# A decoder layer on eight cores: weight chunks issued two ahead, and the second LayerNorm's statistics taken another way

## The chip, the cores and the metric

The kernel runs on the 8 cores of one Trainium2 chip, in float32. Every core runs the same program on 32 of the 256 positions. The metric is the device time in microseconds of the slowest core. The cores exchange nothing.

## The reference

One post-norm layer with model width D = 1024, 256 positions and one batch:

```python
proj = x @ w_in                                   # q, k, v, lru branch, lru gate: 5 x 512 columns
attn = moba_attention(q, k, v)                    # 8 heads of 64, causal, ALiBi; one block of 256 keys
xr   = causal_depthwise_conv(xr, conv_w, conv_b)  # 4 taps
lru  = rg_lru(xr, ...) * gelu(gr)                 # scan over the positions
mix  = concatenate([attn, lru]) @ w_out
x    = layer_norm(ALPHA * x + mix, ln1_g, ln1_b)  # ALPHA = 2 ** 0.25
h    = square(relu(x @ w_up + b_up))              # 1024 -> 4096
h    = h @ w_down + b_down                        # 4096 -> 1024
x    = layer_norm(ALPHA * x + h, ln2_g, ln2_b)    # mean and variance over the 1024 columns
```

The weights are 2.5 M, 1 M, 4 M and 4 M numbers, 46 MB. Each core reads all of them.

## The kernel before

**Weights.** They stand in DRAM as 46 chunks of 128 partitions x 2048 numbers (1 MB). Chunks 0 to 9 are w_in, 10 to 13 w_out, 14 to 29 w_up, 30 to 45 w_down (`w_dn`). A ring of 17 chunk slots in SBUF takes them in this order. SP issues every transfer (L184 to L204). Ahead of chunk n it waits until chunk n - 17 has been used (`used`, L194), so up to 17 chunks can be asked for at a time. A chunk in slot s counts up `slot_in[s]` by 16 when it has landed, one for each DMA engine; `arrived(n)` is that wait. The last chunk goes in four pieces (L198), of 1024, 512, 256 and 256 columns, each with a semaphore of its own (`last_in`). The second half of it (row tile 31) is laid out so that these pieces hold columns 0 to 127, 128 to 191 and 192 to 255 of all four column groups (`LAST`).

**Layout of the rows.** The 32 positions of a core are held four times over the 128 partitions: partition group g (32 partitions) holds columns 256 g to 256 g + 255. So a row of the model is spread over four partition groups, and a mean over it takes a product with `mean_w`, a matrix that adds the four groups and divides by D.

**Down projection.** `down(f)` (L404) handles row tile f of 32: the 128 hidden rows in `h_t` against 1024 columns of weights, as four matmuls of 32 x 256 that go to the four partition groups of one PSUM bank. In float32 each is recorded as two. Two row tiles share a chunk, and the first of them waits for it. `start_from_residual` (L425) has filled the bank with the residual plus bias, less its row mean, ahead of it. Behind some row tiles `keep_busy` (L434) transposes the identity into an unused bank; `WARM` says how many times behind which row tile.

**Second LayerNorm.** Behind the last matmul, DVE takes bn_stats and bn_aggr over the 256 columns of each partition (L680, L682), forms mean and second moment, TensorE adds them over the four groups (L458), DVE copies them and forms the variance (L687, L689) and scales (L691), ACT takes the square root (L534), and DVE the reciprocal and the output `y` (L694, L697). SP stores it (L204).

**Order of the work.** Each engine's order is the order of the code; semaphores join them. ACT and DVE have nothing to do between the evictions of `h_t` and `res2` and the second LayerNorm.

## Time and profile before

| | us |
|---|---|
| median of two runs | 162.88 (161.81 to 163.95) |
| the profiled run | 162.43 |
| its span, slowest core (6) | 160.7 |
| spans of the other cores | 158.0 to 159.9 |

The span goes from a core's first instruction to its last. TensorE is busy for 119.2 us of it, DVE for 32.2, ACT for 29.6. TensorE's busy time is no measure of its load, since matmuls are pipelined and its clock has two levels: a granted clock of 1.00 is 2.4 GHz, 0.50 is 1.2 GHz. "DMA share" is the mean busy share of the core's 16 DMA engines. In a timeline, the second column is how long a merged row of instructions lasts, and the brackets give the idle time ahead of it and what ended it.

### The profile page before, as it was taken

How to read it: one execution, taken by the hardware profiler on the slowest of the kernel's cores; microseconds unless marked ns; L12 is line 12 of the kernel's file. 1: busy time of each engine (PE TensorE's matmuls, PEld its weight loads, DVE VectorE, ACT ScalarE, POOL GpSimd, SP SyncE). 2: the span in 40 equal slices, each digit the busy share in tenths (PEclk: the TensorE clock that was granted, in tenths of full speed). 3: DMA queues.
4: the chain of work that ended last, by engine and by line, in shares of the span. 5: the costliest groups of instructions: out<-in, count | busy, mean ns of one | idle time of the engine just before them, and what ended most of it. 6: DMA issues, size and time to landing. Idle time of an engine off the chain costs nothing.

```text
span 160.7 us, 2081 instructions; the slowest of 8 cores (158.0 to 160.7 us)
## 1 busy us (share of the span) xinstructions
PE 119.2 (74%) x897; PEld 63.7 (40%) x897; DVE 32.2 (20%) x89; ACT 29.6 (18%) x56; POOL 6.1 (4%) x22
## 2 busy tenths in 40 slices
PE   0009999999999899999489983667824674549970
PEld 0008868478888543466222220012311211213440
DVE  0007049920030486202410210012000000000023
ACT  3000020510699716162200010000100000000000
POOL 7000610000000000000000000000000000000000
PEclk9999999959999999999956999555795555865697
DMA  3999999999999999999999999999999999999700
GB/s 120 243 294 305 350 341 343 334 353 316 347 359 332 343 322 353 359 330 332 355 320 341 322 312 322 330 359 332 330 343 330 359 357 330 330 353 319 247 13 33
DMA packets 7649, 49.87 MB, mean 310 GB/s; under 512 B 980, under 2 KB 1364, under 8 KB 1748
## 3 DMA queue, kind: packets, MB, share of 16 engines
q1 hardware_dynamic: 7640, 49.74, 92.8%
q8 instruction: 7, 0.11, 0.3%
q14 instruction: 2, 0.02, 0.0%
HBM read 49.60 MB, written 0.13 MB: 309 GB/s over the span
## 4 chain that ended last, share of the span: by engine, by line
PE 47%; DMA 45%; SPq 3%; DVE 2%; issue 1%; ACT 0%
DMA ring<-w_dn_dram 21%; PE bank L259 20%; DMA ring<-w_up_dram 18%; PE bank L325 9%; DMA xt<-xt_dram 7%; PE bank L417 4%; SPq L200 3%; PE bank L252 3%; PE bank L437 2%; PE bank L305 2%; PE bank L372 2%; PE bank L292 2%; PE bank L394 1%; PE bank L359 1%; PE bank L339 1%
## 5 line engine op out<-in xcount | busy, mean ns | idle before, releaser
L259 PE MATMUL bank<-xt,ring 128*128 128x256 f32 x128 | 31.9, 412 | 11.8 <-DMA xt<-xt_dram 11.8
L417 PE MATMUL bank<-ring,decay 128*32 128x256 f32 (+2 forms) x272 | 26.2, 521 | 14.1 <-DMA ring<-w_dn_dram 14.1
L259 PEld LDWEIGHTS bank<-xt,ring 128*128 128x128 f32 x128 | 26.5, 209 | 17.3 <-DMA xt<-xt_dram 11.7
L394 PE MATMUL bank<-ring,root 128*32 128x512 f32 x128 | 19.6, 750 | 6.4 <-DMA ring<-w_up_dram 5.9
L417 PEld LDWEIGHTS bank<-ring,decay 128*32 128x32 f32 x272 | 8.8, 139 | 28.6 <-DMA ring<-w_dn_dram 19.3
L325 PE MATMUL bank<-ring,xt 128*128 128x512 f32 x32 | 14.2, 595 | 0.0
L394 PEld LDWEIGHTS bank<-ring,root 128*32 128x32 f32 x128 | 3.9, 126 | 20.0 <-DMA ring<-w_up_dram 10.6
L680 DVE BATCH_NORM_STATS2 part_stats<-bank 128x6 f32<-128x256 f32 x1 | 0.4, 433 | 46.1 <-PE bank L417 46.1
L325 PEld LDWEIGHTS bank<-ring,xt 128*128 128x128 f32 x32 | 5.9, 191 | 7.1 <-issue 7.1
L534 ACT ACTIVATE dev<-neg_var,eps 128x1 f32<-128x1 f32 x1 | 0.3, 295 | 42.1 <-DVE neg_var L689 42.1
L532 ACT COPY decay<-bank 128x512 f32<-128x512 f32 x2 | 1.2, 586 | 32.6 <-PE bank L401 32.6
L668 DVE TENSOR_TENSOR gate_r<-bank,spread 128x512 f32<-128x512 f32 x2 | 1.4, 692 | 25.4 <-PE bank L394 25.4
L581 DVE SCALAR_TENSOR_TENSOR xc<-xrp,par,xc 128x256 f32<-128x256 f32 x12 | 5.8, 485 | 0.4
L437 PE MATMUL bank<-ident 128*128 128x128 f32 x21 | 5.0, 373 | 0.0
L252 PE MATMUL bank<-ring,spread_w 4*128 4x512 f32 x10 | 4.8, 608 | 0.0
L437 PEld LDWEIGHTS bank<-ident 128*128 128x128 f32 x21 | 3.0, 181 | 4.1 <-issue 4.1
L475 ACT COPY xrp<-bank 128x256 f32<-128x256 f32 x4 | 1.5, 374 | 13.5 <-PE bank L259 13.5
L597 DVE TENSOR_TENSOR gate_i<-gate_i,xc 128x1024 f32<-128x1024 f32 x1 | 1.2, 1227 | 13.4 <-ACT gate_i L490 13.4
L305 PE MATMUL bank<-ring,xt 128*32 128x128 f32 x128 | 3.9, 274 | 0.0
L305 PEld LDWEIGHTS bank<-ring,xt 128*32 128x32 f32 x128 | 3.4, 110 | 1.1 <-issue 1.1
L372 PE MATMUL bank<-ring,cat 128*32 128x256 f32 x64 | 3.7, 380 | 0.0
L292 PE MATMUL bank<-xc,gate_w 128*128 128x256 f32 x16 | 3.6, 379 | 0.0
(129 smaller groups left out, 80.8 us busy)
## 6 DMA issues: line engine op xcount, KB each, us to landing
ring<-w_up_dram SPq DMA_DIRECT2D x16, 1024.0 KB, 27.2
ring<-w_dn_dram SPq DMA_DIRECT2D x15, 1024.0 KB, 33.4
ring<-w_in_dram SPq DMA_DIRECT2D x10, 1024.0 KB, 21.3
ring<-w_out_dram SPq DMA_DIRECT2D x4, 1024.0 KB, 33.6
xt<-xt_dram SPq DMA_DIRECT2D x1, 1024.0 KB, 10.5
ring<-w_dn_dram SPq DMA_DIRECT2D x1, 512.0 KB, 31.8
prob<-gates_dram SPq DMA_DIRECT2D x1, 256.0 KB, 13.0
ring<-w_dn_dram SPq DMA_DIRECT2D x1, 256.0 KB, 31.0
```

The source lines that it names most:

```text
L200: sy.dma_start(slot(n), src).then_inc(slot_in[n % RING], 16)
L252: pe.matmul(bank[2 + n][:, :], spread_w[:, :], rows[:, 512 * n:512 * (n + 1)], start=True, stop=True).then_inc(spread_ok, 1)
L259: i = pe.matmul(dst, w[:, j % 2, k, :], xt[:, k, :], start=k == 0, stop=k == KT - 1)
L292: i = pe.matmul(bank[(0, 1, 6, 7)[j]][:, n * SEQ:(n + 1) * SEQ], gate_w[:, n, j, :], xc[:, j * SEQ:(j + 1) * SEQ], start=True, stop=True)
L305: i = pe.matmul(dst[g * OWN:(g + 1) * OWN, 0:P], xt[:, k, FIRST_OWN:], w[:, k % 4, g * P:(g + 1) * P], start=k == 0, stop=k == KT - 1)
L325: i = pe.matmul(bank[4 + s][:, :], xt[:, k, s * P:(s + 1) * P], w[:, k % 4, :], start=k == 0, stop=k == KT - 1)
L339: i = pe.matmul(bank[2 + n][g * OWN:(g + 1) * OWN, 0:SEQ], qt[:, h, :], kt[:, h // 2, :], start=True, stop=True)
L372: i = pe.matmul(bank[3][g * OWN:(g + 1) * OWN, 0:QW], cat[:, k, :], w[:, n % 2, g * QW:(g + 1) * QW], start=n == 0, stop=n == KT - 1)
L394: i = pe.matmul(bank[4 + u][g * OWN:(g + 1) * OWN, :], x1_t[:, k % 2, (k // 2) * OWN:(k // 2 + 1) * OWN], w[:, g, :], start=k == 0, stop=k ...
L417: i = pe.matmul(bank[1][g * OWN:(g + 1) * OWN, a:c], h_t[:, u, b, g0 * OWN:(g0 + 1) * OWN], w[:, G * a + g * (c - a):G * a + (g + 1) * (c ...
L437: pe.transpose(bank[7][:, 0:P], ident[:, :], ident[:, :])
L581: V.scalar_tensor_tensor(dst, xrp[:, j, t:t + SEQ], par[:, c:c + 1], bias_t[:, j, :] if t == 0 else dst, ALU.mult, ALU.add).then_inc(conv_ ...
```

## The change

It has two parts.

**Issue of the chunks.** From chunk 2 on, SP first waits until chunk n - 2 has landed, and then, as before, until the slot is free. The four pieces of the last chunk are issued together behind the wait for chunk 43.

**Second LayerNorm.** The mean no longer comes from the finished sums. The residual part has mean zero, so the mean is that of the down projection, and this is the product of `h_t` with the row sums of the weights. DVE and ACT form these row sums over D, one value for each weight row, while the chunks are there: DVE tiles 0 to 7 and then the odd ones, ACT the even ones from 8, and both share the three pieces of tile 31. The results stand in `w_sums`. TensorE multiplies them, one tile behind (`add_mean`), into bank 4. The down projection's columns are now in two banks, 0 to 127 (bank 1) and 128 to 255 (bank 0), so each row tile has eight matmuls of 128 columns in place of four of 256. ACT squares each half with an accumulated sum as soon as it is complete, TensorE adds these sums over the groups on top of an epsilon term, and the square root takes them with minus the squared mean as its bias. DVE scales in two halves. The `keep_busy` behind tile 29 is gone.

```diff
+AHEAD, PACED = 2, 2
-WARM = {23: 3, 24: 3, 25: 3, 26: 3, 27: 6, 29: 3}
+WARM = {23: 3, 24: 3, 25: 3, 26: 3, 27: 6}
+BY_ACT = [*range(8, FF // P, 2), FF // P]
+BY_DVE = [n for n in range(FF // P + len(LAST) - 1) if n not in BY_ACT]
...
+                if n >= PACED:
+                    sy.wait_ge(*arrived(n - AHEAD))
                 if n >= RING:
                     sy.wait_ge(*used(n - RING))
...
-                for m, (a, c) in enumerate(LAST if last else [(0, QW)]):
-                    if m > 0:
+                for m, (a, c) in enumerate(LAST if last else [(0, HZ), (HZ, QW)]):
+                    if last and m > 0:
                         pe.wait_ge(last_in[1 + m], 16)
+                    half = a // HZ
                     for g in range(G):
-                        i = pe.matmul(bank[1][g * OWN:(g + 1) * OWN, a:c], h_t[:, u, b, g0 * OWN:(g0 + 1) * OWN],
-                                      w[:, G * a + g * (c - a):G * a + (g + 1) * (c - a)], start=False,
-                                      stop=last and c == QW)
+                        first = G * a + g * (c - a) if last else g * QW + a
+                        i = pe.matmul(bank[1 - half][g * OWN:(g + 1) * OWN, a - half * HZ:c - half * HZ],
+                                      h_t[:, u, b, g0 * OWN:(g0 + 1) * OWN], w[:, first:first + c - a], start=False,
+                                      stop=last and c in (HZ, QW))
...
+            def add_mean(f, piece=0):
...
+                pe.wait_ge(*summed(f + piece))
+                for g in range(G):
+                    i = pe.matmul(bank[4][g * OWN:(g + 1) * OWN, 0:1], h_t[:, u, b, g0 * OWN:(g0 + 1) * OWN],
+                                  w_sums[:, f + piece:f + piece + 1], start=f == 0, stop=last)
...
+            for half in range(2):
+                pe.wait_ge(z_sq_ok, half + 1)
+                i = pe.matmul(bank[2][:, 0:1], mean_w[:, :], z_sq[:, half:half + 1], start=False, stop=half == 1)
...
+                A(w_copied[:, 0:end - first], slot(DN0 + f // 2)[:, first:end], ACT.Copy, scale=1.0 / D,
+                  accum_out=w_sums[:, n:n + 1]).then_inc(act_sum_ok, 1)
+            for half in range(2):
+                act.wait_ge(z_ok[half], 1)
+                A(squares[:, half * HZ:(half + 1) * HZ], bank[1 - half][:, 0:HZ], ACT.Square,
+                  accum_out=z_sq[:, half:half + 1]).then_inc(z_sq_ok, 1)
+            act.wait_ge(z_sq_mean_ok, 1)
+            act.wait_ge(neg_sq_ok, 1)
+            A(dev[:, 1:2], bank[2][:, 0:1], ACT.Sqrt, bias=neg_sq[:, :]).then_inc(y_dev_ok, 1)
...
+                V.tensor_scalar(w_scaled[:, 0:end - first], slot(DN0 + f // 2)[:, first:end], 1.0 / D, 0.0, ALU.mult,
+                                ALU.add, accum_out=w_sums[:, n:n + 1]).then_inc(dve_sum_ok, 1)
+
+            dve.wait_ge(z_mean_ok, 1)
+            V.tensor_scalar(neg_sq[:, :], bank[4][:, 0:1], bank[4][:, 0:1], -1.0, ALU.mult,
+                            ALU.mult).then_inc(neg_sq_ok, 1)
```

On SP, at the end of the stream, the program before asks for the chunks of w_down by the free slots alone (`up_used` counts the chunks of w_up that are used):

```order
L200 DMA ring<-w_dn_dram 128x2048 [waits mix_used]
L200 DMA ring<-w_dn_dram 128x2048 [waits up_used] x14
L198 DMA ring<-w_dn_dram 128x1024 [waits up_used]
L198 DMA ring<-w_dn_dram 128x512
L198 DMA ring<-w_dn_dram 128x256 x2
L204 DMA out_dram<-y 128x256 [waits y_ok]
```

The changed one has a landing in each wait:

```order
L211 DMA ring<-w_dn_dram 128x2048 [waits up_used,slot_in6]
L211 DMA ring<-w_dn_dram 128x2048 [waits up_used,slot_in7]
L211 DMA ring<-w_dn_dram 128x2048 [waits up_used,slot_in8]
L209 DMA ring<-w_dn_dram 128x1024 [waits up_used,slot_in9]
L209 DMA ring<-w_dn_dram 128x512
L209 DMA ring<-w_dn_dram 128x256 x2
L215 DMA out_dram<-y 128x256 [waits y_ok]
```

The last chunk (45) now waits for slot 9, which is chunk 43; nothing else moved on this queue.

On TensorE, the end of the program before (L417 is the down projection, L458 the product of the statistics):

```order
L417 MATMUL bank<-ring,decay 32x256 [waits last_in0]
L417 MATMUL bank<-ring,decay 32x256 x3
L417 MATMUL bank<-ring,decay 32x128 [waits last_in1]
L417 MATMUL bank<-ring,decay 32x128 x3
L417 MATMUL bank<-ring,decay 32x64 [waits last_in2]
L417 MATMUL bank<-ring,decay 32x64 x3
L417 MATMUL bank<-ring,decay 32x64 [waits last_in3]
L417 MATMUL bank<-ring,decay 32x64 x3
L458 MATMUL bank<-quarter,quarter_w 128x2 [waits moment_ok]
```

and of the changed one, from the same piece but one on (L429 is the down projection, L447 the row sums' product, L491 that of the squares):

```order
L429 MATMUL bank<-ring,decay 32x128 [waits last_in1]
L429 MATMUL bank<-ring,decay 32x128 x3
L447 MATMUL bank<-w_sums,decay 32x1 [waits act_sum_ok]
L447 MATMUL bank<-w_sums,decay 32x1 x3
L429 MATMUL bank<-ring,decay 32x64 [waits last_in2]
L429 MATMUL bank<-ring,decay 32x64 x3
L447 MATMUL bank<-w_sums,decay 32x1 [waits dve_sum_ok]
L447 MATMUL bank<-w_sums,decay 32x1 x3
L429 MATMUL bank<-ring,decay 32x64 [waits last_in3]
L429 MATMUL bank<-ring,decay 32x64 x3
L447 MATMUL bank<-w_sums,decay 32x1 [waits act_sum_ok]
L447 MATMUL bank<-w_sums,decay 32x1 x3
```

Between the pieces of the last tile stand products that wait for ACT and DVE; the squares' product comes behind all of them.

On ACT, from the first LayerNorm on (L525, L527), the program before has the evictions of `x1_t` and `h_t` (L529, L532) and then one instruction:

```order
L525 ACTIVATE root,sq_sum<-kt,neg_local 128x256 [waits local_ok]
L527 ACTIVATE dev<-bank,eps 128x1 [waits var_ok]
L529 COPY root<-bank 128x256 [waits x1t_ok]
L532 COPY decay<-bank 128x512 [waits ht_ok] x2
L534 ACTIVATE dev<-neg_var,eps 128x1 [waits neg_var_ok]
```

and the changed one has 13 row sums and two squares behind the evictions, of which these are the last:

```order
L579 ACTIVATE gate_r,w_sums<-ring 128x1024 [waits act_sum_ok,slot_in10]
L579 ACTIVATE gate_r,w_sums<-ring 128x1024 [waits act_sum_ok,last_in0]
L579 ACTIVATE gate_r,w_sums<-ring 128x256 [waits act_sum_ok,last_in2]
L583 ACTIVATE root,z_sq<-bank 128x128 [waits z_ok0]
L583 ACTIVATE root,z_sq<-bank 128x128 [waits z_ok1]
L587 ACTIVATE dev<-bank,neg_sq 128x1 [waits neg_sq_ok,z_sq_mean_ok]
```

The sum of tile 30 and that of one piece of tile 31 now stand ahead of the squares on one queue.

## Rows read from the trace of the kernel before

**Rows 1.** The page: the span, and the rate in 40 slices of 4.02 us

```profile
span 160.7 us, 2081 instructions; the slowest of 8 cores (158.0 to 160.7 us)
...
GB/s 120 243 294 305 350 341 343 334 353 316 347 359 332 343 322 353 359 330 332 355 320 341 322 312 322 330 359 332 330 343 330 359 357 330 330 353 319 247 13 33
```

**Rows 2.** Windows at the end of the stream, core 6 (the last three: clock, DMA share, GB/s)

```profile
130.00:146.00 16.00, 9.37 (x83) 3.38 (x83) 0.00 (x0) 0.00 (x0) 0.00 (x0) 0.61 0.99 341
146.00:148.00 2.00, 1.81 (x12) 0.70 (x11) 0.00 (x0) 0.00 (x0) 0.00 (x0) 0.50 1.09 342
148.00:150.00 2.00, 2.00 (x16) 0.82 (x19) 0.00 (x0) 0.00 (x0) 0.00 (x0) 0.50 0.91 221
150.00:152.00 2.00, 2.00 (x19) 0.75 (x19) 0.00 (x0) 0.00 (x0) 0.00 (x0) 0.57 0.90 321
152.00:155.00 3.00, 3.00 (x41) 1.65 (x37) 0.00 (x0) 0.00 (x0) 0.00 (x0) 1.00 0.10 36
```

**Rows 3.** Timeline of core 6, row tiles 22 to 31 and the output's issue

```profile
143.24 1.93 PE L417 MATMUL bank<-ring,decay 128*32 128x256 f32 x16 [2.07 <-DMA ring<-w_dn_dram]
...
145.10 0.90 PE L437 MATMUL bank<-ident 128*128 128x128 f32 x3
...
146.19 1.08 PE L417 MATMUL bank<-ring,decay 128*32 128x256 f32 x8 [0.19 <-DMA ring<-w_dn_dram]
...
151.73 0.64 PE L417 MATMUL bank<-ring,decay 128*32 128x256 f32 x8
...
154.59 1.08 PE L417 MATMUL bank<-ring,decay 128*32 128x256 f32 x32
...
158.60 0.35 SPq L204 DMA_DIRECT2D out_dram<-y  x1
```

**Rows 4.** The line that issues the last chunk's four pieces, core 6

```profile
L198 SPq DMA_DIRECT2D ring<-w_dn_dram x4: 1384/2692/6717, 121.3 to 132.7; - x4
...
DMA to landing us min/median/max: 21.7/27.8/31.8
```

**Rows 5.** Timeline of core 3, last piece and output's issue

```profile
154.56 0.16 PEld L417 LDWEIGHTS bank<-ring,decay 128*32 128x32 f32 x8 [0.17 <-DMA ring<-w_dn_dram]
...
157.81 0.35 SPq L204 DMA_DIRECT2D out_dram<-y  x1
```

**Rows 6.** The DMA view, issues: count, KB each, median us to landing

```profile
ring<-w_dn_dram SPq DMA_DIRECT2D x15, 1024.0 KB, 33.4
...
out_dram<-y SPq DMA_DIRECT2D x1, 128.0 KB, 1.7
```

**Rows 7.** The chain in order of time: start, us, what

```profile
69.70 1.88 PE bank L305 x64
...
72.56 1.13 PE bank L359 x32
```

**Rows 8.** Groups by line and shape: count, busy us, mean ns

```profile
L599 DVE SCALAR_TENSOR_TENSOR root<-gate_r,root 128x1024 f32<-128x1024 f32 x1 | 1.2, 1226 | 4.7 <-ACT gate_r L502 4.7
...
L502 ACT ACTIVATE gate_r<-decay 128x1024 f32<-128x1024 f32 x1 | 1.1, 1057 | 0.0
...
L601 DVE TENSOR_SCALAR root<-root 128x1024 f32<-128x1024 f32 x1 | 0.7, 695 | 0.0
```

**Rows 9.** Timeline of core 6: accumulating activations, and the two LayerNorms' steps

```profile
63.57 0.51 ACT L515 ACTIVATE prob<-prob,neg_max 128x256 f32<-128x256 f32 x1
...
64.15 0.51 ACT L515 ACTIVATE prob<-prob,neg_max 128x256 f32<-128x256 f32 x1
...
79.05 0.36 PE L383 MATMUL bank<-off_sq,mean_w 128*128 128x1 f32 x2
79.45 0.26 ACT L527 ACTIVATE dev<-bank,eps 128x1 f32<-128x1 f32 x1 [0.70 <-PE bank L383]
...
157.56 0.29 ACT L534 ACTIVATE dev<-neg_var,eps 128x1 f32<-128x1 f32 x1 [42.14 <-DVE neg_var L689]
157.89 0.16 DVE L694 RECIPROCAL r_dev<-dev 128x1 f32<-128x1 f32 x1
```

More of the change, by code:

```diff
@@ L445, in _ @@
                     turn_h(0)
-            pe.wait_ge(quarter_w_ok, 1)
             start_from_residual()
+            pe.wait_ge(zeros_ok, 4)
+            pe.matmul(bank[2][:, 0:1], mean_w[:, :], eps_part[:, :], start=True, stop=False)
             pe.wait_ge(ht_out, 1)
@@ L532, in _ @@
                 nc.scalar.copy(h_t[:, u, :, :], bank[6 + u][:, :].rearrange("p (b c) -> p b c", b=4)).then_inc(ht_out, 1)
-            act.wait_ge(neg_var_ok, 1)
-            A(dev[:, 1:2], neg_var[:, :], ACT.Sqrt, bias=eps[:, :], scale=-1.0).then_inc(y_dev_ok, 1)
+            for n in BY_ACT:
+                f, piece = min(n, FF // P - 1), max(0, n - FF // P + 1)
+                first, end = f % 2 * D, (f % 2 + 1) * D
+                if f == FF // P - 1:
+                    first, end = D + G * LAST[piece][0], D + G * LAST[piece][1]
+                    act.wait_ge(last_in[1 + piece], 16)
+                elif f == FF // P - 2:
+                    act.wait_ge(last_in[0], 16)
+                else:
+                    act.wait_ge(*arrived(DN0 + f // 2))
+                if n > BY_ACT[0]:
+                    act.wait_ge(act_sum_ok, BY_ACT.index(n))
+                A(w_copied[:, 0:end - first], slot(DN0 + f // 2)[:, first:end], ACT.Copy, scale=1.0 / D,
+                  accum_out=w_sums[:, n:n + 1]).then_inc(act_sum_ok, 1)
+            for half in range(2):
+                act.wait_ge(z_ok[half], 1)
[4 more added lines that the diff above has]
+            A(dev[:, 1:2], bank[2][:, 0:1], ACT.Sqrt, bias=neg_sq[:, :]).then_inc(y_dev_ok, 1)
         @block.vector
```

76 lines of the change are left out of this document (45 added, 31 removed).

## The prediction

> **What bounds the kernel now.** I read the page first: span 160.7 us on the slowest core, and under the slices a transfer rate that climbs to some 340 GB/s by the fifth slice and stays there until the last three [rows 1]. In between, the 16 DMA engines have no idle time to give: over 130 to 146 us their share is 0.99 at 341 GB/s [rows 2]. So the weights' stream sets the time, and the questions are how it ends and what comes behind it. A 1 MB chunk (1,049 kB) takes 1049/341 = 3.07 us, and the matmuls that use a chunk of the down projection start 3 us apart because they wait for it [rows 3].
>
> The second view is the windows around the end of the stream [rows 2]. The rate falls before the stream is over: 221 GB/s in 148 to 150, 321 in 150 to 152, then 36 GB/s over the last three. The line that issues the last pieces has its last start at 132.7 and a shortest time to landing of 21.7, so the last piece lands at T = 154.4 [rows 4]. From 148 on, 2 x 221 + 2 x 321 + 3 x 36 = 1,192 kB move; at 341 GB/s they would take 3.5 us and be over at 151.5. The 2.9 us in between are engines that have run out of work while one or a few still carry their share. The same skew is seen from the other side: at 146.19 the matmuls get the chunk of row tiles 24 and 25 [rows 3], so three chunks (3,146 kB) are still to land, but only 1.8 x 342 + 1,192 = 1,810 kB are still to move. The average engine is 1,336 kB, or 3.9 us, ahead of the slowest.
>
> The third view is the timeline behind the last piece. On core 3 the weights of the last piece load at 154.56 and the output is issued at 157.81: 3.25 us, all LayerNorm [rows 5]. On core 6 it is 158.60 - 154.4 = 4.2 us, because TensorE, at 1.2 GHz for most of the stretch and with filler transposes between the row tiles, still has 32 matmul records to do at 154.59 [rows 3]. After the issue, 160.7 - 158.6 = 2.1 us remain, and the profiled run took 162.43, so 1.73 us lie outside the span.
>
> **Pacing (DMA issue).** SP now waits, ahead of each of chunks 2 to 45, until the chunk two ahead has landed on all 16 engines. Nothing but DMA issues stands behind this wait on SP; the four pieces of the last chunk go together behind one wait. It removes no byte. It limits how far a fast engine can run ahead to what is left of two chunks, where it is now some ten (33.4 us from issue to landing by 3.07, [rows 6]). So the skew of 3.9 us cannot build up, and the ragged end shrinks: bound below 0, bound above the whole 2.9 us. What it may cost is a queue that runs dry. An output store of 131 kB lands 1.7 us after its issue on an idle queue [rows 6], of which 131/341 = 0.4 is movement: 1.3 us from issue to first data and from last data to landing. The cover is chunk n-1, 3.07 us of work for an engine that is level with the slowest, 3.07 - s for one that is s ahead. An engine idles if s is above 1.8 us; the slowest never does. While fast ones idle, the slow get more of the shared rate, if it is the rate and not the engine that limits them; the page has slices at 359 GB/s [rows 1], so the average isn't the ceiling. I take 0.5 us of cost over the kernel (its bounds: nothing, and the case below), and 0.3 us from last data to landing: T' = 151.5 + 0.3 + 0.5 = 152.3.
>
> The ring's old wait (the slot of 17 chunks ago is free) stays in the same place. At 69.7 us, when the value projection ends and frees two slots [rows 7], the first 17 slices of 4.02 us and a part of the next make about 22 MB [rows 1], so the stream is at chunk 20 while chunk 23 is being asked for; pacing would ask for it when chunk 21 lands, 3 us later. The two waits do not meet.
>
> The Trainium skill ("DMA: Bandwidth & Descriptors", section "Latency and other measured facts") says that HBM access takes 0.2 us on average but 2 us at high load, and that this receipt is the main part of a DMA's fixed cost. By that rule the idle-queue row understates the loop here. Its loop would be that much longer and the queue would run dry at a smaller skew; no row of this trace has a single transfer under load. It is the reading behind the slower rival below.
>
> **The down projection on TensorE.** Per row tile, 8 records of 256 columns become 16 of 128, and 8 records of one column are added (the row sums' product). At 1.2 GHz the 8 take 1.08 us, at 2.4 GHz 0.64 (the rows at 146.19 and 151.73, [rows 3]). For 128 columns a row at full clock has 64 in 1.88 us, so 16 take 0.47 [rows 7]; at half clock I double it, 0.94. One-column records are not in the trace with 32-column weights; the nearest is 32 records of 32 columns in 1.13 us, 0.28 for 8 [rows 7], bound below by 0 and above by twice that at half clock. So a tile costs about 0.75 at full and 1.35 at half clock, against 1.53 us in which half a chunk arrives. Up to tile 22 this is hidden behind the stream.
>
> The Trainium skill ("TensorE: Matmul & The Clock Gate", section "Wait — 56ns, not 53.3ns?") gives about 25 ns as the least distance between matmuls, however few columns they have. By it 8 records cost 0.2 us in place of 0.28, a difference that the stream hides as well.
>
> At the end it counts, with the fillers (0.90 us for three at half clock, [rows 3]). The chunk of tiles 22 and 23 now lands at T' - 4 x 3.07 = T' - 12.3. On core 6 the clock rose about 8.5 us after the same point (143.24, [rows 3]; granted clock 0.57 over 150 to 152, then 1.00, [rows 2]). Up to there 22 to 25 are done: 4 x 1.35 + 3 x 0.83 = 7.9. The rest runs at full clock: 26 to 31 at 0.75, six tiles, and 9 fillers at 0.15 (half of 0.90 for three): 5.9. TensorE then ends at T' - 4.4 + 5.9 = T' + 1.5. Up to T' + 0.9 is free, as ScalarE is busy until then (next part). I carry 0.3 us for this over the cores, since not every core is as late as core 6.
>
> **Row sums on DVE and ACT.** A row tile is summed in one pass of 1,024 columns: DVE between 0.70 (tensor_scalar, no accumulator) and 1.23 us (two-operand form), ACT 1.06 and some 0.1 for the accumulator read [rows 8, 9]. From tile 8 on each engine has one per chunk of 3.07 us; the first eight are all DVE's, at most 2.5 us per chunk. TensorE takes the sums one tile late. All of it is cover by the stream, and costs nothing ahead of the last chunk. SBUF slots of the down chunks are never reused, so SP waits for none of it.
>
> **The tail, new form.** Counted from T', with the four pieces landing at T' - 1.5, - 0.75, - 0.4 and 0 (their sizes by 341 GB/s). ACT sums tile 30 from T' - 1.5 for 1.2, then the piece of 256 columns: an accumulating activation of 256 has a pitch of 0.58 (63.57 to 64.15, [rows 9]), to T' + 0.3. Then two squares of 128 columns. 256 and 1,024 columns differ by 1.06 - 0.51 = 0.55 us [rows 8, 9], so 128 fewer take 0.09 off: 0.49 each, to T' + 1.3. TensorE's product of that to ACT's start is 0.40 (79.05 to 79.45), Sqrt to the reciprocal 0.33 (157.56 to 157.89), the reciprocal, y and the way to SP 0.71 (157.89 to 158.60) [rows 3, 9]: 1.3 + 0.40 + 0.33 + 0.71 = 2.75 us. DVE's two half-wide scalings end by T' + 1.7, ahead of the reciprocal. So the tail goes from 3.25 (core 3) or 4.2 (core 6) to 2.75: the bn_stats chain is gone, but ACT's queue takes its place. I take 2.8.
>
> **The sum.** T' 152.3, TensorE late 0.3, tail 2.8, after the issue 2.1, outside 1.73: 159.2 us. Against the profiled run's own 162.43 that is 2.0% less, against the median 162.88 of the runs shown 2.3% less. About 2% is what a measurement of this kernel can tell from no change, and the forecast sits on that line.
>
> **Rivals.**
> - Better than that. Pacing could also raise the mean rate, if engines that run level disturb each other less: 1% of 147 us is 1.5 us, 157.7 us. For it speak the slices at 357 to 359 [rows 1]; against it the 0.99 share.
> - TensorE late. The fillers and the added records keep it behind the stream, and the clock rises 3 us later than assumed. At half clock half of that is lost, so TensorE ends near T' + 3, 2.1 past the free 0.9, of which 0.3 are in the sum: 161.0 us. For it speaks core 6, where it ended at 155.67, 1.3 us behind the last landing, with less to do; against it that more work in the stretch may raise the clock earlier.
> - The skew is the slow engine's own, not a share that it loses. Then waiting for it saves nothing, T stays 154.5 (core 3), and only the tail gains: 154.5 + 2.8 + 2.1 + 1.7 = 161.1 us. Equally if SP's wait never binds. Against it: in 130 to 146 us the shares are full and the skew is just 3.9 us in 146, so the slow engine is slow by 2.6% only, an amount that a fair share would cover.
> - Slower: the loop closes, and the queue runs dry between chunks. With two chunks in flight the time per chunk is half of a chunk's own time to landing, 1.3 + 3.07 + s by the rows above, and this decides once s, the distance of the first engine to the last in one chunk, is above 1.8 us. At s = 2.1 it is (1.3 + 3.07 + 2.1)/2 = 3.24, 0.17 more per chunk, over 44 chunks 7.3 us: 159.2 + 7.3 = 166.5 us. For it speaks that the skew today is 3.9 us; against it that pacing itself makes the fast engines wait, so that they start the next chunk together.
>
> **How the numbers follow.** The forecast as worked out (158.3 to 160.2): 0.42, of which 0.30 lies under 159.6, that is 2% under the median shown. Better: 0.13. TensorE late: 0.15. Slow engine's own: 0.18. Loop closes: 0.12. Faster by over 2% is 0.30 + 0.13 = 0.43, within 2% 0.12 + 0.15 + 0.18 = 0.45, slower by over 2% 0.12. The range 157.4 to 163.0 leaves out the slower case and the lower half of the better one, about 0.18.
>
> **What would show it.** Right, step by step: the windows at the end keep above 320 GB/s until about 151 and fall within 1 us; the last piece lands between 151.5 and 153; the DMA share stays at 0.97 or more before; the issues' median time to landing drops from some 30 us to under 9; from the last piece to the output's issue there are 2.5 to 3.1 us, with ACT's accumulating activations back to back in it. Wrong: a DMA share under 0.95 in mid-kernel (the loop), a last landing still at 154 (the engine's own), matmuls of tiles 28 to 31 behind the last landing by over 1 us (TensorE late), or tails above 3.2 us.

## The result, and the profile after

The changed kernel takes 179.9 us (median of 12 runs, 178.64 to 182.12), against 162.04 us for the one before on the same chip (10 runs). The ratio is 1.107, with a 95% interval of 1.103 to 1.111: slower, where 159.2 us had been forecast. (The ratio leaves out the runs in which the cores of one die were slowed, so it lies a little under that of the two medians.) The profiled run took 179.6 us, its slowest core (4) has a span of 177.9.

The page of the changed kernel: the span, and in 40 slices of 4.45 us the DMA share (tenths) and the rate.

```profile
span 177.9 us, 3270 instructions; the slowest of 8 cores (173.0 to 177.9 us)
...
DMA  4999898999998989989968988999889998899960
GB/s 140 252 307 326 267 378 219 324 293 308 297 289 251 339 274 322 315 295 317 274 214 311 319 274 267 328 286 319 271 293 308 298 260 287 262 295 317 284 223 29
...
DMA 95%; SPq 1%; PE 1%; ACT 1%; issue 0%; DVE 0%
...
ring<-w_up_dram SPq DMA_DIRECT2D x16, 1024.0 KB, 7.0
ring<-w_dn_dram SPq DMA_DIRECT2D x15, 1024.0 KB, 7.2
```

Where [rows 1] stood near 340 GB/s from the fifth slice on, the rate now goes up and down between 214 and 378 all through. The chain of waits is DMA for 95%. A chunk lands 7.1 us after its issue (33.4 before for w_down, [rows 6]), and since two are in flight, one lands each 3.55 us. The loss is everywhere, not at the end: 44 paced chunks at 3.55 in place of 3.11 us (1,049 kB at 337 GB/s, below) make 19 us.

The same 80 us of both kernels, before first (the last three columns: clock, DMA share, GB/s).

```profile
60.00:140.00 80.00, 57.90 (x515) 21.43 (x513) 10.65 (x31) 9.09 (x17) 0.00 (x0) 0.77 1.00 337
```

```profile
60.00:140.00 80.00, 57.45 (x656) 27.71 (x658) 24.26 (x54) 11.80 (x22) 0.00 (x0) 0.72 0.92 294
```

The engines are idle for 8%, which by itself would give 0.92 x 337 = 310 GB/s. The rest, 16 GB/s, is packets that take longer while they move.

How one turn of the loop goes is seen in the chain of the changed kernel (start, us, what), and beside it in TensorE's timeline, which shows the landing in between, and in windows of 1 us.

```profile
93.57 7.83 DMA ring<-w_up_dram
101.40 0.02 issue
101.42 7.27 DMA ring<-w_up_dram
108.69 0.02 issue
```

```profile
101.45 1.94 PE L404 MATMUL bank<-ring,root 128*32 128x512 f32 x8 [1.24 <-DMA ring<-w_up_dram]
104.44 1.94 PE L404 MATMUL bank<-ring,root 128*32 128x512 f32 x8 [1.06 <-DMA ring<-w_up_dram]
```

```profile
101.00:102.00 1.00, 0.55 (x4) 0.20 (x8) 0.00 (x0) 0.00 (x0) 0.00 (x0) 0.50 1.18 393
102.00:103.00 1.00, 1.00 (x8) 0.00 (x0) 0.00 (x0) 0.00 (x0) 0.00 (x0) 0.50 0.75 229
103.00:104.00 1.00, 0.38 (x4) 0.00 (x0) 0.00 (x0) 0.00 (x0) 0.00 (x0) 0.50 0.61 180
104.00:105.00 1.00, 0.56 (x4) 0.20 (x8) 0.00 (x0) 0.00 (x0) 0.00 (x0) 0.50 1.00 254
```

A chunk lands at 101.40, and 0.02 us later SP issues the one two ahead. The chunk in between lands at 104.4. From 101.42 on only these two are in flight. A window counts a packet in the stretch in which it starts, so its share is rough and can pass 1.00. By the start and end of each packet in the trace, all 16 engines are busy until 103.0, and up to 11 of them are idle between 103.0 and 104.25. These have done their part of the one chunk, and have nothing yet of the other, which was asked for 1.6 to 2.8 us ago. It is so in the mean of the 23 landings of this core in 60 to 140 us: from 2.0 to 2.5 us behind a landing, 13.3 of the 16 engines are busy, and from 4 us on all are.

The trace also has the time at which each of the 16 engines reports its part of a chunk. From the first to the last of them pass 1.2 us on this core (median of the chunks that land in 60 to 140 us; 1.2 to 1.8 on the eight cores), where it was 4.1 us on core 6 before (2.6 to 4.1 on the eight). This is the skew `s` of the prediction.

The tail is as short as forecast. The last piece is issued at 167.7 and lands, with the shortest time of the four, 5.5 us later, at 173.2. The output goes out at 175.64: 2.4 us, against 4.2 and 3.25 before [rows 4, 5]. The line that issues the pieces (with its DMAs' time to landing), and then the chain at the end:

```profile
L209 SPq DMA_DIRECT2D ring<-w_dn_dram x4: 328/428/554, 166.2 to 167.7; - x4
...
DMA to landing us min/median/max: 5.5/5.7/5.9
```

```profile
166.23 5.63 DMA ring<-w_dn_dram
...
171.88 1.16 ACT gate_r L579 x2
...
173.68 0.38 PE bank L447 x16
174.06 0.55 PE bank L491 x4
...
174.63 0.27 ACT dev L587
...
175.13 0.48 DVE y L758
```

The chain starts at the first piece, not the last: ACT's sum of tile 30 is the step that all others line up behind, as the prediction had it.

### The profile page after: what moved, and what is told of

It is laid out like the page before. It is cut to its first block, busy times and chain, and to the rows that moved or that the text cites. A ratio compares the mean times of both kernels' runs of the same rounds, so it can differ in the third digit from the quotient of the medians.

```text
span 177.9 us, 3270 instructions; the slowest of 8 cores (173.0 to 177.9 us)
## 1 busy us (share of the span) xinstructions
PE 128.7 (72%) x1426; PEld 83.7 (47%) x1426; DVE 55.7 (31%) x128; ACT 44.4 (25%) x86; POOL 5.6 (3%) x22
## 4 chain that ended last, share of the span: by engine, by line
DMA 95%; SPq 1%; PE 1%; ACT 1%; issue 0%; DVE 0%
DMA ring<-w_up_dram 32%; DMA ring<-w_dn_dram 32%; DMA ring<-w_in_dram 23%; DMA ring<-w_out_dram 8%; ACT gate_r L579 1%; SPq L196 0%; PE bank L447 0%; PE bank L491 0%; DVE y L758 0%; SPq L194 0%; SPq L193 0%; SPq L195 0%; PE bank L429 0%; ACT dev L587 0%; DVE r_dev L755 0%
## 5 line engine op out<-in xcount | busy, mean ns | idle before, releaser
L429 PE MATMUL bank<-ring,decay 128*32 128x128 f32 (+1 forms) x520 | 29.8, 383 | 17.5 <-DMA ring<-w_dn_dram 17.5
L269 PE MATMUL bank<-xt,ring 128*128 128x256 f32 x128 | 33.0, 422 | 11.7 <-DMA xt<-xt_dram 11.7
L269 PEld LDWEIGHTS bank<-xt,ring 128*128 128x128 f32 x128 | 27.1, 214 | 17.7 <-DMA xt<-xt_dram 11.7
L742 DVE TENSOR_SCALAR_CACHE_REDUCE xc<-ring 128x1024 f32<-128x1024 f32 (+2 forms) x21 | 24.3, 1156 | 30.2 <-DMA ring<-w_dn_dram 29.4
L404 PE MATMUL bank<-ring,root 128*32 128x512 f32 x128 | 22.3, 821 | 12.0 <-DMA ring<-w_up_dram 11.5
L429 PEld LDWEIGHTS bank<-ring,decay 128*32 128x32 f32 x520 | 18.3, 151 | 20.8 <-DMA ring<-w_dn_dram 17.2
L579 ACT ACTIVATE gate_r<-ring 128x1024 f32<-128x1024 f32 (+1 forms) x13 | 13.1, 1008 | 34.0 <-DMA ring<-w_dn_dram 33.9
L447 PEld LDWEIGHTS bank<-w_sums,decay 128*32 128x32 f32 x272 | 11.3, 155 | 1.7 <-ACT gate_r L579 0.9
L447 PE MATMUL bank<-w_sums,decay 128*32 128x1 f32 x272 | 9.0, 193 | 0.2
L466 PE MATMUL bank<-ident 128*128 128x128 f32 x18 | 4.1, 360 | 0.0
```

The source lines that it names most:

```text
L269: i = pe.matmul(dst, w[:, j % 2, k, :], xt[:, k, :], start=k == 0, stop=k == KT - 1)
L404: i = pe.matmul(bank[4 + u][g * OWN:(g + 1) * OWN, :], x1_t[:, k % 2, (k // 2) * OWN:(k // 2 + 1) * OWN], w[:, g, :], start=k == 0, stop=k ...
L429: i = pe.matmul(bank[1 - half][g * OWN:(g + 1) * OWN, a - half * HZ:c - half * HZ], h_t[:, u, b, g0 * OWN:(g0 + 1) * OWN], w[:, first:firs ...
L447: i = pe.matmul(bank[4][g * OWN:(g + 1) * OWN, 0:1], h_t[:, u, b, g0 * OWN:(g0 + 1) * OWN], w_sums[:, f + piece:f + piece + 1], start=f == ...
L466: pe.transpose(bank[7][:, 0:P], ident[:, :], ident[:, :])
L579: A(w_copied[:, 0:end - first], slot(DN0 + f // 2)[:, first:end], ACT.Copy, scale=1.0 / D, accum_out=w_sums[:, n:n + 1]).then_inc(act_sum_ ...
```

## The experiments

They ran on different chips, so each ratio is against the kernel before on its own chip, with its 95% interval. Where an edit is against e1, e1 is the changed kernel without the landing wait.

### The two parts apart

e1 keeps the LayerNorm part and drops the wait; e2 adds the wait alone to the kernel before.

```diff
-AHEAD, PACED = 2, 2
+AHEAD, PACED = 2, 99
```

```diff
+                if n >= PACED:
+                    sy.wait_ge(*arrived(n - AHEAD))
```

> The changed kernel with its new second LayerNorm and without the wait for the chunk two ahead. Theory Q (queue runs dry: the wait two ahead alone costs the time, since from the landing of a chunk to the first data of the next more passes than the other chunk in flight covers): the stream is as before, DMA share 0.99 at about 340 GB/s in mid-kernel, and the time is 160.5 to 162.0 us, that is before less 0.3 to 1.5 us for the shorter tail (2.5 us from the last piece to the output's issue, against 3.25). Rival S (the row sums on DVE and ACT read the weights while they arrive and slow the stream down): the rate falls under 320 GB/s from the first w_down chunks on, and the time is 166 us or more. Rival R (the transfers were slow for a reason of the day or the layout): also slow in w_in and w_up, 175 us or more.

> The kernel before with nothing but the wait for the chunk two ahead. Theory Q: all of the loss is here, chunks land 3.5 us apart in place of 3.07, DMA share near 0.93 and 280 to 300 GB/s, and with the old tail the time is 180 to 182 us. Rival S (row sums slow the stream): 163 us or less, and mid-kernel at 340 GB/s.

e1: 1.002 (0.999 to 1.005). e2: 1.117 (1.112 to 1.121), 181.2 against 161.9 us. The wait is the whole loss: 19.3 us, and the 19 us above are this. A chunk lands 7.1 us after its issue in e2 too (7.2 for w_up, 7.0 for w_down). Its 80 us:

```profile
60.00:140.00 80.00, 54.18 (x453) 18.93 (x456) 9.86 (x30) 9.09 (x17) 0.00 (x0) 0.73 0.94 295
```

### How deep the queue must be

The changed kernel with AHEAD (and PACED) 3, 1 and 4 in place of 2.

```diff
-AHEAD, PACED = 2, 2
+AHEAD, PACED = 3, 3
```

> The changed kernel with the wait set to the chunk three ahead. Theory Q: two chunks in flight, about 6 us, cover the 2 to 3 us from landing to new data and the distance between engines, so the loss goes away nearly whole: 340 GB/s, 159.5 to 162.5 us, and as the engines can run apart by two chunks at most, the ragged end is no longer than in e1_ln_only. Rival W (each wait and single issue costs some 0.4 us of its own, however many chunks are in flight): about 178 us again. In between (164 to 170) would mean a loop of more than 5 us.

> The changed kernel with only one chunk in flight: chunk n is issued when chunk n - 1 has landed. It measures the loop by itself. Theory Q: landing to landing is the loop plus a chunk's own transfer on engines that have nothing else, 1049 kB at about 400 GB/s = 2.6 us. If the loop is 2.0 to 2.5 us under load, a chunk takes 4.6 to 5.1 us and the kernel about 225 to 245 us. With the 1.3 us of the prediction it would be 3.9 us a chunk and some 195 us.

> The changed kernel with the wait set to the chunk four ahead: three in flight. Theory Q: the loop (2 to 3 us) is covered twice over, so nothing more is to be had than in e3_ahead3, 161.3 to 162.3 us. If the little lag of e3_ahead3's average engine (0.5 us behind e1_ln_only at the end) was its queue running dry now and then, it is gone here, with the distance of the slowest engine between that of e3_ahead3 (1.6 us) and e1_ln_only (2.7 us).

| chunks in flight | to landing, us | per chunk | ratio to before |
|---|---|---|---|
| 1 (e4) | 5.0 | 5.0 | one run, 247.7 against 161.9 us |
| 2 (changed kernel) | 7.1 | 3.55 | 1.107 (1.103 to 1.111) |
| 3 (e3) | 9.5 | 3.17 | 1.001 (0.999 to 1.004) |
| 4 (e7) | 12.7 | 3.18 | 1.000 (0.997 to 1.004) |
| up to 17 (e1) | 33.4 (w_down) | not from these | 1.002 (0.999 to 1.005) |

"Per chunk" is the time to landing divided by the chunks in flight. One chunk more and the loss is gone, all of it. In e4, one turn with nothing behind it can be seen. First its 80 us, then the windows of the turn, and TensorE's timeline at it:

```profile
60.00:140.00 80.00, 45.27 (x315) 14.72 (x313) 10.57 (x30) 8.50 (x16) 0.00 (x0) 0.65 0.56 202
...
151.00:151.50 0.50, 0.00 (x0) 0.00 (x0) 0.00 (x0) 0.00 (x0) 0.00 (x0) 0.50 0.74 311
151.50:152.00 0.50, 0.00 (x0) 0.00 (x0) 0.00 (x0) 0.00 (x0) 0.00 (x0) 0.50 0.05 16
152.00:152.50 0.50, 0.27 (x4) 0.20 (x8) 0.00 (x0) 0.00 (x0) 0.00 (x0) 0.50 0.00 0
152.50:153.00 0.50, 0.50 (x4) 0.00 (x0) 0.00 (x0) 0.00 (x0) 0.00 (x0) 0.50 0.00 0
153.00:153.50 0.50, 0.50 (x8) 0.00 (x0) 0.00 (x0) 0.00 (x0) 0.00 (x0) 0.50 1.85 262
```

```profile
152.23 1.94 PE L404 MATMUL bank<-ring,root 128*32 128x512 f32 x8 [3.11 <-DMA ring<-w_up_dram]
```

The last packet ends at 151.8, the landing is seen at 152.2, and the next packet starts at 153.2: 1.35 us in which no engine moves a byte. That is close to the 1.3 us that the prediction took from the output store. But the engines neither stop nor start together, and what one engine loses in a turn is more. Over the 80 us the share is 0.56 at 202 GB/s: a chunk takes 1049/202 = 5.2 us, and for 44% of it, 2.3 us, the average engine has nothing. The expectation had said how to tell: 3.9 us a chunk and some 195 us if the loop is 1.3 us, 4.6 to 5.1 us and 225 to 245 us if it is 2.0 to 2.5. Measured are 5.0 and 247.7 us. So the loop that counts was 2.3 us, with nothing else in flight.

e3 also answers what the pacing was meant for. Its 80 us and its end:

```profile
60.00:140.00 80.00, 62.03 (x844) 35.09 (x842) 30.19 (x64) 15.99 (x29) 0.00 (x0) 0.76 1.00 334
...
146.00:150.00 4.00, 3.25 (x53) 2.74 (x54) 1.51 (x3) 1.44 (x3) 0.00 (x0) 0.50 0.98 330
150.00:152.00 2.00, 2.00 (x29) 1.58 (x29) 0.94 (x2) 0.86 (x2) 0.00 (x0) 0.50 0.96 265
152.00:155.00 3.00, 3.00 (x69) 2.43 (x71) 1.66 (x3) 2.24 (x4) 0.00 (x0) 0.79 0.44 156
```

```profile
L209 SPq DMA_DIRECT2D ring<-w_dn_dram x4: 328/454/647, 146.7 to 148.3; - x4
...
DMA to landing us min/median/max: 6.9/7.2/7.4
```

The ragged end is smaller: 330 GB/s in 146 to 150, and 156 in the last three, where [rows 2] has 221 in 148 to 150 and 36 in the last three. But the last piece lands at 148.3 + 6.9 = 155.2, where e1's lands at 132.0 + 23.5 = 155.5 (below) and that of before at 154.4. From 146 on e3 still moves 4 x 330 + 2 x 265 + 3 x 156 = 2,318 kB; e1 moves 2 x 356 + 2 x 210 + 2 x 307 + 3 x 50 = 1,896 on core 0. The fast engines were held back, and the slow one did not come earlier by what they gave up. It is a levelling in part: first to last report of a chunk are 2.2 to 3.0 us apart on the cores of e3, 2.8 to 4.0 on those of e1. And these are single profiles, but the times of the two kernels agree as well, 162.15 and 162.03 us on one chip.

### Is it the wait, or the depth?

e13 is e2 with the wait ahead of even chunks only, so half as many turns; behind each turn three chunks are in flight, and when it comes one is left, as in e2.

```diff
+                if n >= PACED and n % 2 == 0:
+                    sy.wait_ge(*arrived(n - AHEAD))
```

> e2_pace_only, but only even chunks wait for the chunk two ahead; the odd one is issued right behind the even one. So at each such wait one chunk (3.07 us) is still in flight, as in e2_pace_only, but the wait comes once in two chunks. If the queue runs dry once for each wait by loop minus cover (3.5 us of loop under load less 3.07 of cover, 0.44 us): 22 times 0.44, ratio to before 1.06, some 10 us more than before. Rival B (few bytes in flight slow the stream all the time, gaps or not): in flight are 2 MB on the average as before, so 1.10 or more. If the odd chunks' issue still costs as much: 1.117 as e2_pace_only.

1.096 (1.086 to 1.105). In its 80 us the share is 0.93 at 303 GB/s:

```profile
60.00:140.00 80.00, 53.86 (x452) 18.98 (x450) 10.88 (x32) 9.09 (x17) 0.00 (x0) 0.76 0.93 303
```

Half the waits keep 82% of the loss (0.096 of 0.117), where 1.06 was expected. So the loss is no fixed price per wait on SP: each of the turns that are left costs 1.6 times as much. The loss goes only where two chunks are left at a landing in place of one (e3).

### Halves of a chunk

e8 sends each chunk as two column halves of 512 KB, each waiting for the same half two ahead; e9 is its control, the same halves without the landing waits. e10 is e8 with halves by partitions (0 to 63, 64 to 127).

```diff
-                    sy.dma_start(slot(n), src).then_inc(slot_in[n % RING], 16)
+                    for h in range(2):
+                        if n >= PACED:
+                            sy.wait_ge(*halves(n - AHEAD)[h])
+                        sy.dma_start(slot(n)[:, h * D:(h + 1) * D], src[:, h * D:(h + 1) * D]).then_inc(
+                            (half_in, slot_in)[h][n % RING], 16)
```

> e2_pace_only, but each chunk goes as two transfers of half its columns (512 KB) with a semaphore each, and each half waits for the same half of the chunk two ahead. So still at most 2 MB are in flight, asked for in portions of 0.5 MB: when a half lands, 1.5 MB or 4.6 us of work are left in place of 1 MB or 3.07 us. Theory Q: the loop of 2 to 3 us plus the engines' distance of 1.3 us fits in 4.6 us, so nearly all of the loss goes: 162 to 166 us. Rival B (2 MB in flight are too little for the rate, whatever the portions): 178 us or more. Rival W (each single issue or wait costs on its own): worse than e2_pace_only, 190 us or more.

> e8_halves without any wait for landings: each chunk as two transfers of half its columns, free to be asked for as in the kernel before. It is the control of e8_halves, where rows of 4 KB took the place of rows of 8 KB. Theory P (the portions and their number cost nothing by themselves, e8 lost to the wait alone): 340 GB/s, 162 to 164 us. Rival F (4 KB rows or twice the number of transfers slow the engines): the rate stays under 320 GB/s with full queues, 170 us or more, and then e8_halves says nothing on the wait.

> e8_halves with the portions cut the other way: partitions 0 to 63 and 64 to 127, so rows keep their 8 KB and each engine has four of them per transfer. At most 2 MB in flight, asked for by 0.5 MB. If the cover alone decides (loop of 2 to 3 us against 4.6 us of work left): 162 to 166 us. If the time from the landing to new data grows with what is queued or with the number of transfers, so that a finer portion gains nothing: 178 us or more, as in e2_pace_only and e8_halves.

e8: 1.147 (1.143 to 1.151). e9: 1.074 (1.066 to 1.082), at a full share. Read without the control, e8 would say that finer waits make it worse. With it, the halves cost 7.4% by themselves (14,130 packets in place of 7,649), and the waits 187.8/175.8 = 1.068 on top, less than the 1.117 of e2. The two ran on different chips (163.7 and 163.3 us before), so 1.068 is good to about 0.01. e10 took 228.8 us with the engines full (223 GB/s): transfers over 64 partitions are slow here by themselves, and it says nothing on the wait.

e8 shows that cover isn't all. At each of its landings 1.5 MB are left, 4.6 us of work, and it was expected at 162 to 166 us; it still loses 6.8% to its control. The 80 us of e8, then of e9:

```profile
60.00:140.00 80.00, 52.76 (x422) 18.91 (x420) 11.91 (x33) 9.09 (x17) 0.00 (x0) 0.74 0.95 268
```

```profile
60.00:140.00 80.00, 57.02 (x457) 20.79 (x455) 13.10 (x36) 9.10 (x17) 0.00 (x0) 0.76 1.00 324
```

Of the 56 GB/s between them, idle engines are 0.05 x 324 = 16. The rest is packets that take longer, as it was 16 of 43 in the changed kernel, and no run shows why.

### Why the shorter tail gives nothing

The LayerNorm part cuts the tail, yet e1's ratio is 1.002. The last landing (from the line that issues the pieces: last start plus shortest time to landing) and the tail, on the slowest core of each profile:

| kernel | last landing | output issued | tail |
|---|---|---|---|
| before | 132.7 + 21.7 = 154.4 | 158.60 | 4.2 |
| e11, before again | 132.5 + 23.5 = 156.0 | 160.07 | 4.1 |
| e1 | 132.0 + 23.5 = 155.5 | 158.06 | 2.6 |
| e12, e1 again | 133.7 + 23.7 = 157.4 | 160.28 | 2.9 |
| e15 | 132.4 + 23.6 = 156.0 | 158.44 | 2.4 |
| e18 | 131.5 + 22.6 = 154.1 | 157.47 | 3.4 |

> The kernel before itself, for a profile of it on the same chip as e12_ln_again and for the width of the measurement. Ratio 1.000 within 0.003. Its chunks of w_down should land 3.07 to 3.12 us apart.

> e1_ln_only once more, beside e11_before_again. The tail from the last piece to the output's issue is 2.5 to 2.9 us against 3.3 to 3.4. If the new LayerNorm is worth its tail: ratio 0.995 to 0.997. If something in the w_down stage gives it back (the small products or the halved matmuls; e6_sums_dead says that the sums on DVE and ACT alone do not): ratio 1.000 to 1.003, with last landings 0.5 us or more later than in e11_before_again while the landings up to w_up agree.

e11: 1.000 (0.997 to 1.004). e12: 1.000 (0.997 to 1.003), so e1's result stands. In both pairs of the table the tail is 1.2 to 1.6 us shorter and the last landing 1.1 to 1.4 later. These are single profiles, and the same kernel's landing differs by 1.6 between two of them, so the second half is no more than a hint. The slowest cores also overstate the first half: over the eight cores, the median from the last landing in the trace to the output's issue is 3.3 us in both profiles of the kernel before, 2.6 in e1 and 2.8 in e12. On most cores the new LayerNorm is worth 0.5 to 0.7 us.

The next kernels take away work that could bring it about. e5 leaves the row sums out (`w_sums` is zero, the products with it stay, without waits), so its mean is wrong by that. e6 adds row sums that nobody reads to the kernel before. e14 leaves out the sums of the last two tiles; e16 gives tile 30's sum to DVE; e15 leaves out the products of the row sums of tiles 0 to 29. All but e6 are against e1.

```diff
-                pe.wait_ge(*summed(f + piece))
...
+                if f < FF // P - 2:
+                    return
```

(The first line is e5's, with the loops over `BY_ACT` and `BY_DVE` gone as well; the other two, in `add_mean`, are e15's.)

> e1_ln_only with the row sums of the weights left out: DVE and ACT do not read the weights, w_sums is zero throughout, TensorE's small products stay and no longer wait; so the mean of the second LayerNorm is taken as zero. Theory C (the 34 passes of DVE and ACT over the arriving weights slow the stream by 0.6 to 0.8 us in the w_down stage, and that is what ate the shorter tail): last landing of the slowest core back near 154.5, tail 2.2 to 2.5 us, time 160.2 to 161.2 us, ratio to before 0.990 to 0.996. Rival N (the streams of the runs just differ by chance): ratio as in e1_ln_only, 1.00, less only what the shorter ACT queue gives (up to 0.3 us).

> The kernel before plus the row sums of tiles 0 to 29 on DVE and ACT, results unused, no small products on TensorE, old LayerNorm. Theory C: the stream ends 0.6 to 0.8 us later and so does the kernel, 162.5 to 162.8 us, ratio 1.003 to 1.006. Rival N or a cause on TensorE (the 272 small products, the halves): ratio 1.000 within 0.002.

> e1_ln_only without the row sums of the last chunk (tiles 30 and 31 are left out of w_sums, which holds zeros there); their small products stay. Its tail should be 2.3 to 2.5 us as in e5_no_sums. If the sums of the last chunk delay its landing (e6_sums_dead left them out and was not slower): ratio 0.994 to 0.997. If the late landings come from the rest of the new w_down stage: 0.998 to 1.000.

> e1_ln_only with the small products of tiles 0 to 29 left out on TensorE (their part of the mean is missing); all row sums on DVE and ACT stay. Tail as in e1_ln_only, 2.5 to 2.9 us. If the 240 small products give back what the tail gains: ratio 0.994 to 0.997. If not: 0.999 to 1.002, as e1_ln_only and e12_ln_again.

> e1_ln_only with the sum of tile 30 moved from ACT to DVE. ACT's queue in the tail then starts with the piece of 256 columns at its landing; DVE takes tile 30 (1.3 us) and two pieces (0.77 and 0.5 us) in a row and ends about 1.1 us behind the last landing. The two queues end about level, so the tail is 2.3 to 2.7 us against 2.7 in e1_ln_only, and the ratio 0.997 to 1.001. Of the versions without pacing it is the one that could beat the kernel before.

| kernel | ratio to before |
|---|---|
| e5, no sums | 0.996 (0.993 to 0.999) |
| e6, before + dead sums | 0.998 (0.996 to 1.001) |
| e14, last sums left out | 0.999 (0.994 to 1.003) |
| e15, no products of tiles 0 to 29 | 0.992 (0.988 to 0.996) |
| e16, tile 30 on DVE | 1.002 (0.998 to 1.006) |

The sums ahead of the last chunk cost nothing (e6). ACT's queue at the end isn't what holds the time up: e14 has a shorter one and gains nothing that can be told. e16 doesn't test it, as it moved the queue to DVE: its tail was expected at 2.3 to 2.7 us and is 3.7 on its slowest core, 3.3 in the median. e5 gains 0.4%. The largest step is the products': without 240 of their 272 records, 0.8% come out. Is it their time on TensorE? On core 0 of e1, at full clock:

```profile
152.69 0.88 PE L466 MATMUL bank<-ident 128*128 128x128 f32 x6
153.49 0.65 PE L429 MATMUL bank<-ring,decay 128*32 128x128 f32 x16
...
154.01 0.62 PE L429 MATMUL bank<-ring,decay 128*32 128x128 f32 x16
154.45 0.22 PE L447 MATMUL bank<-w_sums,decay 128*32 128x1 f32 x8
154.51 0.62 PE L429 MATMUL bank<-ring,decay 128*32 128x128 f32 x16
```

A row tile with its products starts 0.50 us after the one before. In e15 the records of three and a half tiles without products take 1.75 us from the first start to the last end:

```profile
154.02 1.75 PE L429 MATMUL bank<-ring,decay 128*32 128x128 f32 x56
```

They are 14 groups of four, one for each partition group, and a record itself lasts 0.3 us, so the groups start (1.75 - 0.3)/13 = 0.11 us apart: 0.45 for a tile. The products add 0.05 to 0.06 us to a tile. Over the last six tiles this is some 0.3 us, of the 1.3 us that 0.8% are, so it is a part at most. And TensorE is late in both: it has fillers up to 153.5 in e1, and no gap after it.

Two kernels with all the work in them try what the fillers do. e17 drops the fillers, e18 moves them ahead.

```diff
-WARM = {23: 3, 24: 3, 25: 3, 26: 3, 27: 6}
+WARM = {20: 3, 21: 3, 22: 3, 23: 3, 24: 3}
```

(e17: `WARM = {}`.)

> The two-part change without its pacing (as e1), and without the filler matmuls that TensorE runs in the last chunks. If TensorE's lateness at the end of w_down is what takes the gain of the shorter tail away (e15 was 0.8% faster than before without the small products), this removes work of TensorE there but may leave it at the lower clock level: last landed piece to output issue 2.5 to 3.0 us over the cores, ratio to before 0.996 to 1.000. If it is not: 1.000 within 0.002, and the tail as in e1 (2.7).

> As e1, but with the filler matmuls moved to chunks 20 to 24 (and fewer), so that TensorE is through with them before the last chunks. If TensorE's lateness there eats the gain of the tail: the granted clock rises before the last chunks, the tail is 2.4 to 2.6 us on all cores, ratio to before 0.993 to 0.997. If it is not: 1.000 within 0.002.

e17: 1.004 (1.002 to 1.007). e18: 1.002 (1.000 to 1.004). Neither gains, and e17 is a little slower than before. The windows of e18's slowest core and its last products tell what happened (the last three columns are the clock, the DMA share and GB/s):

```profile
146.00:150.00 4.00, 3.79 (x102) 3.06 (x101) 1.87 (x4) 1.72 (x4) 0.00 (x0) 0.81 0.97 276
150.00:153.00 3.00, 1.39 (x40) 1.38 (x44) 1.23 (x2) 1.32 (x3) 0.00 (x0) 0.72 0.54 199
153.00:156.00 3.00, 3.00 (x98) 2.90 (x90) 1.38 (x6) 2.22 (x8) 0.00 (x0) 0.55 0.04 12
```

```profile
151.61 0.82 PE L429 MATMUL bank<-ring,decay 128*32 128x128 f32 x16 [1.81 <-DMA ring<-w_dn_dram]
...
153.28 1.07 PE L429 MATMUL bank<-ring,decay 128*32 128x128 f32 x16
154.12 0.30 PE L447 MATMUL bank<-w_sums,decay 128*32 128x1 f32 x8
154.24 0.65 PE L429 MATMUL bank<-ring,decay 128*32 128x128 f32 x8
```

The clock rose early, in 146 to 150. TensorE was then through with its work, waited for the stream until 151.61, and was back near its lower level in 153 to 156, when the last pieces came: a row tile then takes 0.96 us (153.28 to 154.24), and the tail is 3.4 us. So the fillers' place moved the lateness and didn't remove it. e17, without fillers, has a tail of 158.31 - (131.8 + 23.9) = 2.6 us as e1 has, and still a ratio of 1.004; the tail of one profile doesn't tell the time by itself. None of the versions that do all the work is faster than the kernel before.

## Why the prediction was wrong, by its own steps

**Pacing, the queue that runs dry.** This is the step that failed. "I take 0.5 us of cost over the kernel" became 0.44 us per chunk, 19 us over 44 chunks (e2: 19.3 us). Of its parts:
- "1.3 us from issue to first data and from last data to landing" was taken from one store on an idle queue, and this term was too small. With one chunk in flight the average engine had nothing for 2.3 us in each turn (e4). With two, engines were still without the new chunk's data 1.6 us and more after its issue, at 103 to 104 us in the profile after.
- "An engine idles if s is above 1.8 us" is worked out from that term. With 2.3 us in its place the limit is 3.07 - 2.3 = 0.8 us. The measured s was 1.2 to 1.8 us: under the old limit, over the new one. The loop formula with 1.3 gives 5.6 to 6.2 us to landing for such an s; with 2.3 it gives 6.6 to 7.2, and 7.1 was measured. (The 2.3 us hold some of the engines' distance too, so this is an estimate.)
- That the slow engines "get more of the shared rate" while others idle did not show in the time: idle engines cost 27 GB/s of the 43 lost, and the moving ones were slower too, not faster. A packet of 8 KB took 407 ns on core 4 in 60 to 140 us, against 386 before. Why it took longer isn't shown.
- "Pacing itself makes the fast engines wait, so that they start the next chunk together" was the argument against the slower rival. It was right in that s fell from 4.1 us to 1.2. It didn't save the time: each turn of the loop is then as late as the slowest engine, with one chunk left to cover it, and 1.2 us of skew were already too much for a loop of 2.3.

The Trainium skill ("DMA: Bandwidth & Descriptors", section "Latency and other measured facts") has HBM access at 0.2 us on average and 2 us at high load. By that rule the idle row understates the loop. The trace agrees as far as it goes (2.3 us idle for the average engine in a turn of e4, against 1.3 from the idle row; engines dry until up to 2.8 us after an issue in the kernel after), though no run splits it into access and receipt.

**The slower rival** had the right mechanism, two chunks in flight and a time per chunk of half the time to landing. Its size was off: 166.5 us by s = 2.1, measured 179.9. What it lacked was the longer loop: it wanted an s above 1.8, and the measured 1.2 to 1.8 was enough. Its chance of 0.12 was too small: the row it rested on was a store at the end of the kernel, when nothing else moves, and the range's upper end should have been worked out from a loop that is twice as long, (2.6 + 3.07 + 1.8)/2 = 3.7 us per chunk, above the 3.55 measured.

**The ragged end.** T' = 152.3 was wrong a second time, apart from the loop. Where the pacing is free (e3), the end is more even, and the last piece still lands at 155.2. The rival "the skew is the slow engine's own" is right in this: the levelling that e3 does saves nothing, and the time comes out at 1.001 of the kernel before, where the forecast stood 2.0% under its profiled run. The argument against it, that a fair share would cover 2.6%, was no evidence that the share was what the slow engine lacked. Its own 161.1 us took the tail's gain as certain, and without pacing that gain did not come either.

**Row sums, hidden.** Right (e6: 0.998). A sum of 1,024 columns took 1.22 us on DVE and 0.08 for the accumulator read, the upper end of the 0.70 to 1.23 given, and 1.06 + 0.19 on ACT, where 0.1 had been taken for the read:

```profile
170.19 1.06 ACT L579 ACTIVATE gate_r<-ring 128x1024 f32<-128x1024 f32 x1 [2.81 <-DMA ring<-w_dn_dram]
170.19 1.22 DVE L742 TENSOR_SCALAR_CACHE_REDUCE xc<-ring 128x1024 f32<-128x1024 f32 x1 [2.73 <-DMA ring<-w_dn_dram]
...
171.16 0.18 ACT L579 ACTIVATION_READ_ACCUMULATOR gate_r<-ring 128x1 f32 x1
171.34 0.08 DVE L742 DVE_READ_ACCUMULATOR xc<-ring 128x1 f32 x1
```

**The tail.** Right in mechanism and size: 2.8 taken, 2.4 us in the profile after and 2.6 and 2.9 in e1 and e12. ACT's queue was the chain, as said. The squares were cheaper (0.26 + 0.19, not 0.49 each).

**TensorE.** Its cost per tile was set too high: 0.75 and 1.35 us were taken, 0.50 and 0.96 measured from start to start. The products' 0.28 at full clock lies almost wholly beside the other records (154.45 to 154.51): they lengthen a tile by 0.05 to 0.06. (Its sum for the start of the stretch also takes 0.83 us for three fillers where it names 0.90, 0.2 us in all.) "I carry 0.3 us" stands on a sum that was too dear, and yet TensorE is late at the end, by the fillers (e1) or by the lower clock (e18). With the pacing the LayerNorm part does bring its gain: 1.107 against 1.117 in e2, about 1.5 us and good to about 1, where the tails differ by 1.0 (in e2 the last piece lands at 173.3 by the trace and the output goes out at 176.66, 3.4 us later). Without the pacing, or with three in flight, it brings none (e1, e12, e3).

**Open** stay three things: why packets move slower with two chunks in flight, or with halves of them (e8); what takes the gain in the tail (1.2 to 1.6 us on the slowest cores, 0.5 to 0.7 in the median) when nothing is paced, for which there is only the hint of the later last landing; and why e15 gains 0.8%, of which the products' own time on TensorE is some 0.3 of 1.3 us.

## What to carry to other kernels

A wait for a landing ahead of an issue turns a stream into a loop, and the loop's time under load is not that of a single transfer on an idle queue: bound it from above by more than the quiet row, read it from the DMA share of a run with one transfer in flight and not from the gap in which no engine moves, or count in flight what it takes (here two chunks of 1 MB lost 11%, three lost nothing). An uneven end of a stream is only worth removing if the slowest engine would do more when the others stop, which a queue of three chunks tests at no cost. And an experiment that changes the size of transfers needs a control without the wait: here half of what it showed was the size and number of the transfers.

## What the runs showed of the hardware

- With 8 cores reading 1 MB chunks, a chunk took 5.0, 3.55, 3.17 and 3.18 us with 1, 2, 3 and 4 in flight.
- With one chunk in flight, the average DMA engine was idle for 2.3 us of each turn, though no engine moved for only 1.35 us (e4). The 16 engines reported a chunk within 1.2 to 1.8 us (median) with two in flight, within 2.6 to 4.1 with up to 17.
- Sending the same bytes in twice as many transfers, with rows of 4 KB in place of 8 KB, cost 7.4% with full queues (e9). As transfers of 64 partitions the rate was 223 GB/s with the engines full, against 337 (e10).
- An accumulating tensor_scalar of 128 x 1,024 took 1.22 us on DVE, where the plain one took 0.70 [rows 8].
- Eight one-column matmul records behind a row tile's 16 lengthened it from 0.45 to 0.50 us at full clock, though their own row lasts 0.22 us (e15, e1).
- A granted clock of 0.81 was back at 0.55 two stretches later, with TensorE waiting for the stream in between (e18).
